# An expert's row is added one mark after its dot product instead of two

## The chip, the cores and the metric

The kernel runs on one core of a Trainium2 chip. The metric is the device time of one execution in microseconds (us). The kernel before takes 4650.1 us, the median of three runs (4648.79 to 4662.62).

## The reference, cut to what matters

One layer of an encoder trunk: a mixing part (a recurrent group and a window attention, over chunks of 64 frames), then a residual, then a product-key expert layer in which every token picks 16 experts for each of 8 heads, 128 in all, of 16384:

```
q = (t @ w_q) -> top 16 of each half's 128 scores -> best 16 of their sums: expert, gate = softmax(best)
u = take(down, expert)                          # 128 rows of 1024 for each token
act = gelu(einsum('thed,td->the', u, t))        # the dot product
vv = take(up, expert)
out = einsum('the,thed->td', gate * act, vv)    # the add: coefficient times row
x = x + out;  y = RMSNorm(x)
```

There are 1152 tokens: 1024 of a prompt and 128 of eight running streams. The table of the experts holds a down row and an up row side by side, 8 KB for an expert in float32.

## The kernel before, in words

**Tiles.** Tokens go in 9 tiles of 128, a token on each partition. After the input projection and the mixing of a first tile alone, a loop of 8 iterations does two things at a time on the same engines: the mixing and the routing (choice of experts) of tile t + 1, and the expert layer of tile t. After the loop the expert layer of the last tile stands alone.

**A slot.** The expert layer of a tile is 128 slots; slot s is the s-th expert of each of the 128 tokens. For a slot GpSimd gathers 128 rows of 8 KB, 1.05 MB, into one of 8 buffers (`RING = 8`, L1397). VectorE takes the dot product of the down half with the token (L1462). ScalarE makes the coefficient: gelu (L1406) and the gate (L1409). Then the up half, times the coefficient, is added to the tile's sum: either by VectorE in one instruction (L1472), or by TensorE with a diagonal matrix of the coefficient that ScalarE makes (L1416) and four matmul records (L1435). Which slots VectorE adds is the list `ON_VECTOR`, made from the shares in `STAGES`. The buffer is free when the add is over; GpSimd issues the gathers strictly in the order of the slots and waits, before slot s, for the add of slot s - 8.

**Marks.** The order on each engine is written out by hand. The mixing and routing code of each engine calls `slots.upto(m)` at numbered places, marks 1 to 71. `SLOTS_UPTO[m]` says how many slots belong to the marks up to m, 1 to 3 for a mark. At mark m VectorE does the dots of mark m (lag 0) and then its adds of mark m - `ADD_LAG`; ScalarE makes the coefficients and diagonals of mark m - 1; TensorE does its adds of mark m - `ADD_LAG`. So the marks fix where the expert work stands among the other instructions of the same engine, and each engine runs its own instructions in that order, waiting on semaphores.

**Stages of a tile.** Marks 1 to 7: token shift, low-rank projections, decays (L733 to L773 on VectorE, L894 to L918 on TensorE). Marks 8 to 16: products of the factors and five steps of an inverse (L935 to L978; VectorE adds each step's result, L796). Marks 17 to 21: four chunk transitions (TensorE L1008 to L1012, VectorE L814, ScalarE L692, in which ScalarE's copy of chunk n stands ahead of its next mark). Marks 22 to 28: four state steps and the group norm. Marks 29 to 37: attention, a head at a mark (VectorE L863 to L868, ScalarE exp L705 and copy L708, TensorE L1077, L1093, L1108). Marks 38 to 49: output projection and expert queries with weights that are streamed in (L1168, L1185). Marks 50 to 71: the choice of the experts, on VectorE alone (L1217 to L1291).

Of the kernel before, what the change touches and what calls it, by code (L numbers as in the profile page):

```python
# [94 lines left out]
def project(nc, A, C):  # L95

    with ExitStack() as ctx:
# [143 lines left out]
        def _(pe):  # L241
# [67 lines left out]
          (59, 17, 0.0),  # L309
          (67, 13, 0.0),  # L310
          (71, 6, 0.3))
ADD_LAG = 2


def stage_tables():
# [8 lines left out]
    for s in range(SLOTS):  # L324
        mark = min(next(m for m, n in enumerate(upto) if n > s) + ADD_LAG, MARKS)
        owed += share[mark]
# [11 lines left out]
class Experts:  # L338
# [18 lines left out]
    def finish(self):  # L357
        self.upto(MARKS + ADD_LAG)
        assert all(n == SLOTS for n in self.done)
        self.last()  # L360
# [40 lines left out]
def mix_and_route(nc, A, C):  # L401
# [4 lines left out]
    with ExitStack() as ctx:  # L406
# [957 lines left out]
        with ExitStack() as own:  # L1364
# [36 lines left out]
            def experts_scalar(act, t):  # L1401
                def coefficients(slots):

                    for s in slots:
                        act.wait_ge(dotted.sem, dotted.due(t, s + 1))
                        act.activation(coef[:, s:s + 1], coef[:, s:s + 1], ACT.Gelu).then_inc(gelued.sem, 1)  # L1406
                    for s in slots:
                        act.wait_ge(gelued.sem, gelued.due(t, s + 1))
                        act.activation(coef[:, s:s + 1], coef[:, s:s + 1], ACT.Copy, scale=gate_c[:, s:s + 1])\  # L1409
                           .then_inc(coefs.sem, 1)  # L1410
                    for s in slots:
                        if s in ON_PE:
                            n = ON_PE.index(s)
                            act.wait_ge(coefs.sem, coefs.due(t, s + 1))
                            act.wait_ge(pe_used.sem, pe_used.due(t, n + 1))
                            act.activation(diag[:, n % DIAGS, :], ident[:, :], ACT.Copy, scale=coef[:, s:s + 1])\  # L1416
                               .then_inc(diags.sem, 1)

                def last():
                    act.wait_ge(ssq2_ready.sem, ssq2_ready.due(t, 1))  # L1420
                    act.activation(stat[:, 3:4], stat[:, 3:4], ACT.Sqrt).then_inc(std2_ready.sem, 1)
                    act.wait_ge(y_ready.sem, y_ready.due(t, 1))
                    act.dma_start(A["y"][bass.ds(t * P, P), :], y_out).then_inc(y_stored.sem, 16)

                return Experts((coefficients, 1), last=last)

            def experts_tensor(pe, t):
                def add(slots):
# [9 lines left out]

                return Experts((add, ADD_LAG), last=lambda: None)

# [10 lines left out]
            def experts_vector(dve, t):  # L1451
# [42 lines left out]

                return Experts((dots, 0), (add, ADD_LAG), last=last)

# [26 lines left out]
            @block.scalar  # L1523
            def _(act):
                act.sem_inc(tile_end.sem, 1)
                with act.Fori(0, T) as t:
                    slots = experts_scalar(act, t)
                    mix_scalar(act, t + 1, m, slots)
                    route_scalar(act, t + 1, slots)
                    act.sem_inc(tile_end.sem, 1)  # L1530
                    slots.finish()
                experts_scalar(act, T).finish()
# [124 lines left out]
```

## Time and profile before

| | |
|---|---|
| median of three runs | 4650.1 us |
| the profiled execution: time / span | 4646.38 / 4644.6 us |
| busy: TensorE matmul, VectorE, ScalarE, GpSimd | 72%, 64%, 31%, 29% of the span |
| mean granted TensorE clock | 0.858 |
| bytes moved, mean rate | 1410.30 MB, 304 GB/s |
| gathers of expert rows (queue q0) | 1152 issues, 1208.03 MB, 67.0% of the 16 DMA engines' span |

PE is TensorE's matmuls, PEld its weight loads, DVE VectorE, ACT ScalarE, POOL GpSimd. Engine times are of one profiled execution. "A <- B" in a list of waits reads: A sat idle and B ended that. The granted clock is in parts of full speed (2.4 GHz); 0.50 is 1.2 GHz. The DMA share is the mean busy share of the core's 16 DMA engines.

### The profile page before, as it was taken

Reading aid. Unit: us, or ns where it says so; the run is one execution under the profiler, and the core shown is the slowest. Engines: PE = TensorE matmul, PEld = TensorE weight load, DVE = VectorE, ACT = ScalarE, POOL = GpSimd, SP = SyncE. Lnnn points to the kernel's source line nnn. Section 1 sums busy time; section 2 is a strip of 40 time slices with the busy share of each in tenths; the row PEclk is TensorE's granted clock in tenths of the full one; section 3 lists DMA queues with packets and bytes.
Section 4 is the critical chain, followed back from the end, with each engine's and each line's share of the span. In section 5 each row is a group of like instructions: output and inputs, shape, how many; then the busy total and the mean of one; then the engine's idle time right before and its main releaser. Section 6 shows DMA issues by size and latency. Waiting matters only on the chain.

```text
span 4644.6 us, 47848 instructions
## 1 busy us (share of the span) xinstructions
PE 3353.9 (72%) x13632; PEld 1869.8 (40%) x13632; DVE 2973.0 (64%) x6193; ACT 1426.4 (31%) x4142; POOL 1353.7 (29%) x1160
## 2 busy tenths in 40 slices
PE   9987728776877677757776777687767767776556
PEld 5546505342534253425343443354334424452122
DVE  1104267667766776777677767676867586759565
ACT  1002112523252325232423242334333333433122
POOL 0000013333333333333232333232323242324343
PEclk9997758898889797989898989789878988898778
DMA  4111447988898789878987898799879997989898
GB/s 178 59 63 36 127 163 294 359 357 318 322 369 357 301 319 365 352 297 326 372 351 289 342 371 343 274 358 382 342 278 362 356 358 267 365 344 368 317 381 364
DMA packets 228898, 1410.30 MB, mean 304 GB/s; under 512 B 34211, under 2 KB 40739, under 8 KB 77654
## 3 DMA queue, kind: packets, MB, share of 16 engines
q0 software_dynamic: 165888, 1208.03, 67.0%
q1 hardware_dynamic: 60102, 181.96, 10.3%
q10 hardware_dynamic: 2592, 16.66, 0.9%
q8 instruction: 128, 2.10, 0.2%
q14 instruction: 188, 1.54, 0.1%
HBM read 1387.39 MB, written 20.41 MB: 303 GB/s over the span
## 4 chain that ended last, share of the span: by engine, by line
DMA 31%; DVE 23%; PE 15%; issue 12%; ACT 4%; POOL 1%; DVEq 0%; POOLq 0%; ACTq 0%; SPq 0%
DMA ex_rows<-experts,ex_expert_c 22%; DMA mx_ex<-w_q 7%; PE mx_ps L1435 7%; DVE ex_rows L1462 6%; DVE ex_x2c L1472 4%; PE mx_ps L1185 2%; PE mx_ps L1168 1%; DVE mx_pqb L1285 1%; DMA mx_ex<-w_out 1%; DVE mx_fac L1286 1%; DVE mx_pqb L1283 1%; POOL ex_rows L1397 1%; ACT L1406 1%; DVE mx_fac L1233 1%; DVE mx_pqb L1225 1%
## 5 line engine op out<-in xcount | busy, mean ns | idle before, releaser
L1397 POOL DMA_INDIRECT ex_rows<-experts,ex_expert_c x1152 | 1348.9, 1171 | 3263.6 <-DVE ex_x2c L1472 1295.4
L1435 PE MATMUL mx_ps<-ex_rows,ex_diag 128*128 128x512 f32 x3132 | 1737.4, 702 | 516.3 <-ACT ex_diag L1416 479.5
L1462 DVE CUSTOM_DVE_ANT_0 ex_rows<-ex_rows,ex_tnc 128x1024 f32<-128x1024 f32 x1152 | 1391.6, 1223 | 754.3 <-DMA ex_rows<-experts,ex_expert_c 731.6
L1435 PEld LDWEIGHTS mx_ps<-ex_rows,ex_diag 128*128 128x128 f32 x3132 | 655.5, 222 | 1422.8 <-issue 940.9
L1406 ACT ACTIVATE ex_coef<-ex_coef 128x1 f32<-128x1 f32 x1152 | 208.1, 199 | 1255.0 <-DVE ex_coef L1462 1250.5
L1472 DVE SCALAR_TENSOR_TENSOR ex_x2c<-ex_rows,ex_coef,ex_x2c 128x1024 f32<-128x1024 f32 x369 | 473.1, 1282 | 144.9 <-ACT ex_coef L1409 143.3
L1416 ACT ACTIVATE ex_diag<-cn_ident,ex_coef 128x128 f32<-128x128 f32 x783 | 292.1, 397 | 24.4
L1409 ACT ACTIVATE ex_coef<-ex_coef,ex_gate_c 128x1 f32<-128x1 f32 x1152 | 279.2, 284 | 4.7
L260 PE MATMUL psP<-pj_w_in_sb,pj_hT 128*128 128x432 f32 x768 | 279.6, 526 | 0.0
L260 PEld LDWEIGHTS psP<-pj_w_in_sb,pj_hT 128*128 128x128 f32 x768 | 145.4, 190 | 130.1 <-issue 130.1
L229 DVE TENSOR_SCALAR pj_proj_sb<-psP,pj_rstd_a 128x432 f32<-128x432 f32 x27 | 18.0, 668 | 278.2 <-PE psP L260 243.8
L1406 ACT ACT_TABLE_LOAD x129 | 165.5, 1283 | 5.8 <-DVEq L1492 2.3
L1185 PE MATMUL mx_ps<-mx_arT,mx_fac 128*128 128x128 f32 x864 | 121.6, 305 | 37.7 <-DMA mx_fac<-w_q 27.5
L1185 PEld LDWEIGHTS mx_ps<-mx_arT,mx_fac 128*128 128x128 f32 x864 | 116.6, 219 | 48.2 <-DMA mx_fac<-w_q 30.6
L1093 PE MATMUL mx_ps<-cn_ident,mx_k 128*128 128x128 f32 x128 | 31.2, 331 | 143.7 <-ACT mx_k L705 139.4
L1141 ACT ACTIVATE mx_pqk<-mx_ps 128x512 f32<-128x512 f32 x36 | 21.5, 597 | 367.4 <-PEq L1189 367.4
L898 PE MATMUL mx_ps<-cn_ident,mx_lora 128*128 128x128 f32 x9 | 4.3, 475 | 165.1 <-ACT mx_lora L637 165.1
L971 PE MATMUL mx_ps<-mx_fac,mx_ex 128*128 128x128 f32 x416 | 65.6, 323 | 54.6 <-DVE mx_p_cur L796 54.6
L1218 DVE MAX8 mx_fac<-mx_pqk 128x8 f32<-128x128 f32 x144 | 28.7, 279 | 114.1 <-ACT mx_pqk L1145 114.1
L1185 PE MATMUL mx_ps<-mx_arT,mx_ex 128*128 128x128 f32 x576 | 73.2, 281 | 34.9 <-DMA mx_ex<-w_q 32.7
L1462 DVE DVE_READ_ACCUMULATOR2_ANT ex_coef<- 128x1 f32 x1152 | 94.9, 82 | 0.0
L1093 PEld LDWEIGHTS mx_ps<-cn_ident,mx_k 128*128 128x128 f32 x128 | 15.9, 157 | 196.1 <-ACT mx_k L705 182.2
(297 smaller groups left out, 4109.8 us busy)
## 6 DMA issues: line engine op xcount, KB each, us to landing
mx_fac<-w_q SPq DMA_DIRECT2D x54, 512.0 KB
mx_ex<-w_out SPq DMA_DIRECT2D x36, 512.0 KB
mx_ex<-w_q SPq DMA_DIRECT2D x36, 512.0 KB
ex_rows<-experts,ex_expert_c POOLq DMA_INDIRECT x1152
mx_p_cur<-w_q SPq DMA_DIRECT2D x27, 512.0 KB
mx_xs<-w_q SPq DMA_DIRECT2D x27, 512.0 KB
proj_rows<-pj_proj_sb ACTq DMA_DIRECT2D x9, 1296.0 KB, 4.7
mx_p_cur<-proj_rows SPq DMA_DIRECT2D x9, 1296.0 KB, 7.8
```

What stands on the lines that cost most here:

```text
L260: last = pe.matmul(psP[:, g, 0:PG], hT[:, par, k, :], w[:, k, g * PG:(g + 1) * PG], start=k == 0, stop=k == KC - 1)
L971: last = pe.matmul(ps[:, 2 + h // 4, (h % 4) * P:(h % 4 + 1) * P], pw[:, i % 2, h, :], powT(h), start=True, stop=True)
L1093: last = pe.transpose(ps[:, m["prT_bank"][d], n * P:(n + 1) * P], m["sc"][d][:, n * P:(n + 1) * P], ident[:, :])
L1168: last = pe.matmul(bank(2 + n), aT[:, k, :], w[:, n * 512:(n + 1) * 512], start=k == 0, stop=k == KC - 1)
L1185: last = pe.matmul(ps[:, 2 + g, j * P:(j + 1) * P], w[:, k, :], aT[:, k, :], start=k == 0, stop=k == KC - 1)
L1397: pool.indirect_dma_start(rows[:, s % RING, :], None, A["experts"], bass.IndirectOffsetOnAxis(expert_c[:, s:s + 1], 0))\
L1406: act.activation(coef[:, s:s + 1], coef[:, s:s + 1], ACT.Gelu).then_inc(gelued.sem, 1)
L1409: act.activation(coef[:, s:s + 1], coef[:, s:s + 1], ACT.Copy, scale=gate_c[:, s:s + 1])\
L1416: act.activation(diag[:, n % DIAGS, :], ident[:, :], ACT.Copy, scale=coef[:, s:s + 1])\
L1435: last = pe.matmul(bank(6 + c), diag[:, n % DIAGS, :], up[:, r, c * 512:(c + 1) * 512], start=n == 0, stop=n == len(ON_PE) - 1)
L1462: dve.tensor_tensor_reduce(out=down[:, r, :], in0=down[:, r, :], in1=tnc[:, :], scale=1.0, scalar=0.0, op0=ALU.mult, op1=ALU.add, accum_ou ...
L1472: dve.scalar_tensor_tensor(out=x2c[:, :], in0=up[:, r, :], scalar=coef[:, s:s + 1], in1=x2c[:, :], op0=ALU.mult, op1=ALU.add)\
```

## The change

The lag of the adds falls from 2 to 1, and the lag of the coefficients, 1 as before, gets a name. On VectorE and TensorE the add of a slot of mark m - 1 now stands at mark m. `ON_VECTOR` is made with the same lag, so the list is redrawn: 40 slots instead of 41, mostly shifted by one slot (9, 11, 13 ... become 10, 12, 14 ...). At the end of a tile one mark less is left over behind mark 71.

```diff
-ADD_LAG = 2
+COEF_LAG, ADD_LAG = 1, 1
...
-                return Experts((coefficients, 1), last=last)
+                return Experts((coefficients, COEF_LAG), last=last)
```

## Rows read from the trace of the kernel before

**Rows 1.** The page: the last chain by line; two groups (busy us, mean ns | idle before).
```profile
DMA ex_rows<-experts,ex_expert_c 22%; DMA mx_ex<-w_q 7%; PE mx_ps L1435 7%; DVE ex_rows L1462 6%; DVE ex_x2c L1472 4%; PE mx_ps L1185 2%; PE mx_ps L1168 1%; DVE mx_pqb L1285 1%; DMA mx_ex<-w_out 1%; DVE mx_fac L1286 1%; DVE mx_pqb L1283 1%; POOL ex_rows L1397 1%; ACT L1406 1%; DVE mx_fac L1233 1%; DVE mx_pqb L1225 1%
...
L1462 DVE CUSTOM_DVE_ANT_0 ex_rows<-ex_rows,ex_tnc 128x1024 f32<-128x1024 f32 x1152 | 1391.6, 1223 | 754.3 <-DMA ex_rows<-experts,ex_expert_c 731.6
...
L1472 DVE SCALAR_TENSOR_TENSOR ex_x2c<-ex_rows,ex_coef,ex_x2c 128x1024 f32<-128x1024 f32 x369 | 473.1, 1282 | 144.9 <-ACT ex_coef L1409 143.3
```

**Rows 2.** Waits of the whole run: us in total, times, longest us.
```profile
DVE ex_rows L1462 <- DMA ex_rows<-experts,ex_expert_c: 731.6, 437, 5.6
```

**Rows 3.** One tile, by stage: length, busy us (instructions), clock, DMA share, GB/s.
```profile
2018.90:2065.40 46.50, 27.25 (x63) 11.53 (x64) 34.43 (x48) 20.52 (x50) 9.00 (x8) 0.75 0.56 210
2065.40:2136.00 70.60, 57.68 (x318) 42.80 (x317) 47.79 (x62) 21.29 (x69) 21.65 (x21) 0.90 0.82 307
2136.00:2166.60 30.60, 26.29 (x276) 17.19 (x274) 24.53 (x57) 7.37 (x28) 11.88 (x11) 0.94 0.94 350
2166.60:2210.10 43.50, 30.26 (x102) 15.38 (x101) 32.07 (x51) 14.23 (x52) 18.17 (x16) 0.92 0.89 333
2210.10:2276.20 66.10, 43.36 (x109) 20.68 (x110) 39.53 (x81) 41.84 (x92) 17.03 (x17) 0.79 0.89 355
2276.20:2306.00 29.80, 22.39 (x56) 9.35 (x54) 22.35 (x33) 9.99 (x24) 11.34 (x10) 0.99 0.98 383
2306.00:2363.70 57.70, 43.92 (x309) 38.49 (x310) 24.92 (x47) 11.66 (x39) 10.70 (x10) 0.95 0.82 330
2363.70:2458.00 94.30, 69.31 (x131) 26.71 (x130) 91.60 (x294) 27.07 (x99) 43.34 (x33) 0.89 0.96 374
```

**Rows 4.** Pieces of the last chain in the attention: start, us, what.
```profile
2202.33 11.51 DMA ex_rows<-experts,ex_expert_c
...
2217.37 0.16 DVE mx_ast L868
...
2267.45 0.17 DVE mx_ast L868
```

**Rows 5.** VectorE's waits: windows 2065.4:2136, :2166.6, :2210.1, :2276.2, :2363.7 (two rows).
```profile
DVE ex_rows L1462 <- DMA ex_rows<-experts,ex_expert_c: 21.1, 12, 4.0
...
DVE ex_rows L1462 <- DMA ex_rows<-experts,ex_expert_c: 6.4, 7, 1.4
...
DVE ex_rows L1462 <- DMA ex_rows<-experts,ex_expert_c: 9.7, 8, 2.4
...
DVE ex_rows L1462 <- DMA ex_rows<-experts,ex_expert_c: 23.5, 13, 2.8
...
DVE ex_x2c L1472 <- ACT ex_coef L1409: 17.6, 2, 11.6
DVE ex_rows L1462 <- DMA ex_rows<-experts,ex_expert_c: 12.5, 7, 2.5
```

**Rows 6.** Timeline, PE, marks 2 and 3: start, us, instruction [idle before].
```profile
2029.61 0.48 PE L898 MATMUL mx_ps<-cn_ident,mx_lora 128*128 128x128 f32 x1 [17.52 <-ACT mx_lora L637]
...
2031.96 5.50 PE L1435 MATMUL mx_ps<-ex_rows,ex_diag 128*128 128x512 f32 x8 [1.45 <-ACT ex_diag L1416]
2037.30 1.02 PE L904 MATMUL mx_ps<-cn_w2a,mx_loraT 128*128 128x512 f32 x2
```

**Rows 7.** Timeline of the chunk transitions, one round: VectorE's step, ScalarE's diagonal.
```profile
2154.89 1.76 DVE L814 SCALAR_TENSOR_TENSOR cn_G<-cn_ident,mx_pc,mx_ps 64x64 f32<-64x64 f32 x8
...
2158.31 0.40 ACT L1416 ACTIVATE ex_diag<-cn_ident,ex_coef 128x128 f32<-128x128 f32 x1
```

**Rows 8.** Timeline of one head of the attention: TensorE's adds, ScalarE's diagonal.
```profile
2235.41 3.70 PE L1435 MATMUL mx_ps<-ex_rows,ex_diag 128*128 128x512 f32 x8
...
2236.28 0.40 ACT L1416 ACTIVATE ex_diag<-cn_ident,ex_coef 128x128 f32<-128x128 f32 x1
```

**Rows 9.** The last tile's expert layer, its beginning, columns as in Rows 3.
```profile
4310.00:4350.00 40.00, 18.27 (x20) 5.86 (x20) 18.55 (x26) 5.06 (x24) 12.42 (x12) 0.63 0.69 254
```

**Rows 10.** Waits of VectorE in the last tile's expert layer, window 4278.3:4640.
```profile
DVE ex_rows L1462 <- DMA ex_rows<-experts,ex_expert_c: 145.8, 96, 5.4
```

## The prediction, made before the changed kernel was run

> **What bounds the kernel now.** I read the page's last chain first: gathers of expert rows are its largest part, 22% [rows 1]. The list of waits says what that is: VectorE stands 731.6 us in front of a dot product whose row has not landed, 437 times, 1.7 us each [rows 2]. Since GpSimd issues a gather only when the buffer's old row has been added, the ring of 8 buffers is a loop: add, free, gather, land, dot, add. A gather is a long step of it, 11.51 us in a piece of the chain in the attention [rows 4]. Next I cut one tile into its stages [rows 3]. VectorE's row waits lie in marks 8 to 49: 21.1, 6.4, 9.7, 23.5 and 12.5 us in the five windows, 73.2 us a tile [rows 5]. Marks 50 to 71 have none to speak of: VectorE is busy 91.6 of 94.3 us. And the DMA engines are not full while VectorE waits: their share is 0.82 and 0.89 in the two largest of those stages, and they move up to 383 GB/s in another [rows 3]. Rows are late because they are asked for late.
>
> **What the change does to the loop.** A mark holds about two slots. With a lag of 2 a buffer is held through two marks after its dot; of 8 buffers four to five hold rows that wait for their add, so the gather for the second slot of mark m + 1 goes out only when mark m's adds are done. With a lag of 1 it goes out a mark earlier. A head's mark lasts 66.1 / 9 = 7.3 us [rows 3], and one wait averages 23.5 / 13 = 1.8 us, 4.0 at most [rows 5]. A mark earlier covers each of them, so nearly all 73 us of row waits go. No bytes are added or saved, no gather is added; VectorE has 40 adds a tile instead of 41 and TensorE 88 instead of 87.
>
> What is late next is the question, since the adds now need coefficients of the same mark: ScalarE makes those of mark m - 1 at its own mark m, behind its own mixing work. With a lag of 2 they had been ready a mark before. Behind a waiting VectorE add stand the mixing instructions of that mark; behind a waiting TensorE add stand the products for the mixing, and ScalarE and VectorE wait for these. On VectorE the dots come first (two of 1.22 us [rows 1]) and hide most of it. On TensorE nothing does. I went through a tile stage by stage, and put TensorE's add of a slot at 1.9 us (half of the 3.70 for two) [rows 8].
>
> Marks 1 to 7: **+6**. The adds of slots 0 and 1 (5.50 us) now stand in front of the transposes at L898, not behind, and wait for the diagonals that came at 2031.96; L898 starts near 2037.3 instead of 2029.61. Then come 0.9 us of transposes, 0.6 of ScalarE's copy, 1.2 of coefficients and the add of slot 2 (1.9), and L904 starts near 2041.8 instead of 2037.30: +4.5 [rows 6]. The add of slot 9 in front of the factors' transposes adds 1.9. No row waits pay for it here. Bounds +3 and +8.
>
> Marks 8 to 16: **-9**. Row waits of 21.1 us go [rows 5], but TensorE is busy 57.7 of 70.6 us [rows 3], and after each step of the inverse it must now wait for ScalarE's two copies and the diagonal, 1.3 to 1.9 us in about four marks, and 4 us at mark 8. 21 less 12 is 9. Bounds 0 and -16.
>
> Marks 17 to 21: **+6**. TensorE used to run its four transitions ahead. Now its adds of a mark need the diagonal that ScalarE makes behind the copy for the chunk before: from the end of L814 (2156.65) to the end of the diagonal (2158.71) are 2.1 us [rows 7]. Then an add of 1.9, a transition of 1.8, and L814 of 1.76: a round of 7.6 us, where VectorE alone needs two dots, an add (1.28) at most [rows 1] and L814, up to 5.5. Three rounds of +2 are 6; the 6.4 us of row waits gone are already in VectorE's figure. Bounds 0 and +10.
>
> Marks 22 to 28: **-5**. ScalarE runs free behind the dots here, so nothing new is coupled; of 9.7 us of row waits half comes back, as TensorE's adds and state steps follow each other. Bounds -1 and -8.
>
> Marks 29 to 37: **-9**. Of 23.5 us of row waits, part goes into TensorE's new wait: it began its adds at 2235.41, and the diagonal of the same mark was ready at 2236.68, 1.3 us later [rows 8]; the table load and exp that ScalarE does behind it run beside the adds. A head took 7.15 us (2217.37 to 2267.45, seven of them [rows 4]), of which 23.5 / 9 = 2.6 were row waits; 1.3 of them comes back in every head whose adds end last, and up to 1.9 where two slots stand on TensorE. I take 1.0 gained in each of nine marks. Bounds -3 and -18.
>
> Marks 38 to 49: **-5**. 12.5 us of row waits, but the DMA share is 0.98 in the first window [rows 3], where weights are streamed; a gain is only that two gathers (1.05 MB at 383 GB/s, 2.7 us each) were done before. The adds of slots 84 to 89 follow ScalarE's query copies now as before (17.6 us of waits [rows 5]); one more of them waits, hidden by VectorE's later wait for the last scores; without this cover it costs two dots, 2.4 us. Bounds 0 and -8.
>
> Marks 50 to 71: **0**. VectorE-bound; one add less (1.3), one TensorE add more at the very end (1.9). Bounds -1 and +1.
>
> Sum of a tile: 6 - 9 + 6 - 5 - 9 - 5 + 0 = -16; eight tiles -128 us. **The last tile** has no mixing, so the order on TensorE and ScalarE is the same; only VectorE's adds come a mark sooner. It loses 145.8 us in row waits [rows 10], but most of that is the gathers' own transfer: idle DMA time is 0.31 x 40 = 12.4 us in its first 40 us [rows 9]. I take 12, bounds 4 and 20. Together -140: 4646.4 - 140 = 4506 for the profiled execution; the median of before lies 3.7 higher, so 4510.
>
> **The rivals.** *Slower.* The new wait of TensorE for the same mark's diagonal takes over in marks 2 to 37, and the gaps pull its clock down. The same eight matmuls of two slots took 5.50 us behind an idle stretch and 3.70 in a busy one [rows 6, 8], 0.9 us a slot; 48 slots are on TensorE up to mark 38, 43 us a tile if all ran at 1.2 GHz. My sum has +28 given back against it: 12 within marks 8 to 16, 6 in marks 1 to 7, 6 in 17 to 21, 4 in the attention. From 16 us more a tile on, the gain is gone; at 32 more (two thirds of the cold clock's price) it is +16 a tile: 4646 + 128 - 12 + 4 = 4766. For it: TensorE is busy 82 to 86% in marks 8 to 21 [rows 3]. Against: the gaps that row waits make now are longer than the new ones (1 to 2 us), and the granted clock is 0.90 to 0.94 there [rows 3]. The Trainium skill (TensorE: Matmul & The Clock Gate, Part 1: The HAM clock gate) says that the throttled clock is the default and that activity releases it; by that rule the short new gaps would have to keep it throttled for this rival, and the trace agrees with the rule in that the 5.50 us stand behind a long idle stretch.
>
> *Much faster.* TensorE and ScalarE have slack enough, and half of the row waits of marks 8 to 49 come back with nothing in their place: -36 a tile, -20 in the last: 4646 - 288 - 20 + 4 = 4342. For it: no engine but VectorE is full for long. Against: the rounds above.
>
> *No change.* The rows land earlier only in order, since the transfers are the limit: 0.94 to 0.98 share in three stages [rows 3]. Then only marks 8 to 16 and 29 to 37 have anything to give, and the start takes it: 4640. Or the change doesn't do what it says: where an add waits for its coefficient anyway, as in marks 43 to 48, it moves nowhere; if that held everywhere the time would be 4650. VectorE waits for a coefficient only there [rows 5], so I doubt it.
>
> **How the numbers follow.** My forecast 0.62, much faster 0.13, no change 0.12, slower 0.13. A measurement of this kernel tells about 0.3% (14 us) from no change. The bounds of the stages together, as independent errors, are some 14 us a tile, 110 us in all: the likeliest case alone is 4400 to 4620. The range reaches up through the no-change case and a little into the faster one, 4370 to 4645, and leaves out most of the slower case and half of the faster one. Faster by over 0.3%: 0.62 + 0.13 + 0.02 = 0.77; within: 0.10; slower: 0.13.
>
> **What would show it.** VectorE's row waits fall from 73 us a tile to under 20; "PE L1435 <- ACT ex_diag" grows in marks 2 to 21; L904 starts 4 to 5 us later after L733; the windows of marks 1 to 7 and 17 to 21 are longer, those of 8 to 16 and 29 to 37 shorter, 50 to 71 equal. The last tile's first windows show a DMA share near 1. I am wrong if row waits stay (the transfers are the limit), or if TensorE's waits for the diagonals cost more than the row waits did.

## The result, and the profile after

The changed kernel takes 4719.7 us, the median of four runs (4715.7 to 4721.0), beside 4654.1 for the kernel before (now also four runs, 4648.8 to 4662.6): a ratio of 1.0138, 95% interval 1.0119 to 1.0157. It is slower by 66 us, where I forecast 140 us less. The page first: its last chain by line, and the groups of the adds and dots (busy us, mean ns | idle before).

```profile
PE 32%; DVE 22%; DMA 12%; ACT 10%; issue 9%; POOL 0%; DVEq 0%; ACTq 0%; POOLq 0%; SPq 0%; PEldq 0%
...
L1435 PE MATMUL mx_ps<-ex_rows,ex_diag 128*128 128x512 f32 x3168 | 1851.8, 734 | 994.6 <-ACT ex_diag L1416 988.7
...
L1462 DVE CUSTOM_DVE_ANT_0 ex_rows<-ex_rows,ex_tnc 128x1024 f32<-128x1024 f32 x1152 | 1374.4, 1222 | 255.1 <-DMA ex_rows<-experts,ex_expert_c 233.8
...
L1472 DVE SCALAR_TENSOR_TENSOR ex_x2c<-ex_rows,ex_coef,ex_x2c 128x1024 f32<-128x1024 f32 x360 | 462.0, 1283 | 384.1 <-ACT ex_coef L1409 383.2
```

Against [rows 1, 2]: the waits for rows fell from 731.6 to 233.8 us, as forecast. VectorE's waits for coefficients grew from 143.3 to 383.2 us; the chain, led by DMA before, is now led by TensorE. TensorE's wait for diagonals, 988.7 us, is 479.5 on the page of before. The same tile as in [rows 3], cut at the same marks (the two windows of marks 38 to 49 are one here, and the last one reaches to the next tile's first dot):

```profile
2054.40:2106.90 52.50, 28.97 (x57) 12.00 (x58) 35.80 (x51) 20.61 (x51) 8.46 (x8) 0.73 0.52 201
2106.90:2178.70 71.80, 60.41 (x321) 42.84 (x320) 46.92 (x62) 21.03 (x69) 24.48 (x23) 0.93 0.82 303
2178.70:2222.80 44.10, 29.09 (x262) 18.02 (x260) 24.26 (x59) 7.39 (x29) 10.87 (x11) 0.77 0.68 270
2222.80:2262.00 39.20, 30.94 (x110) 16.17 (x110) 31.55 (x51) 12.87 (x46) 14.36 (x14) 0.87 0.88 338
2262.00:2327.80 65.80, 46.82 (x117) 20.93 (x118) 39.41 (x82) 43.21 (x99) 23.16 (x20) 0.82 0.95 375
2327.80:2409.20 81.40, 65.96 (x362) 47.35 (x362) 45.33 (x76) 21.36 (x62) 18.97 (x17) 0.95 0.91 358
2409.20:2521.30 112.10, 74.35 (x141) 28.68 (x139) 97.14 (x303) 30.80 (x106) 44.28 (x38) 0.86 0.95 374
```

Marks 17 to 21 stand out: 44.1 us for 30.6, the clock at 0.77 for 0.94, the DMA share at 0.68 for 0.94. In that window VectorE waits for the transitions and TensorE for the diagonals (us, times, longest):

```profile
DVE cn_G L814 <- PE mx_ps L1012: 19.7, 4, 6.5
...
PE mx_ps L1435 <- ACT ex_diag L1416: 13.2, 4, 3.9
```

One round of it in the timeline (start, us, instruction [idle before]); rows of ScalarE, TensorE and VectorE put in order of time:

```profile
2191.68 1.76 DVE L814 SCALAR_TENSOR_TENSOR cn_G<-cn_ident,mx_pc,mx_ps 64x64 f32<-64x64 f32 x8 [6.47 <-PE mx_ps L1012]
...
2193.47 0.77 ACT L692 ACTIVATE cn_H<-mx_ps 64x256 f32<-64x256 f32 x2 [7.00 <-DVE cn_G L814]
...
2195.09 0.40 ACT L1416 ACTIVATE ex_diag<-cn_ident,ex_coef 128x128 f32<-128x128 f32 x1
...
2195.54 3.54 PE L1435 MATMUL mx_ps<-ex_rows,ex_diag 128*128 128x512 f32 x4 [3.91 <-ACT ex_diag L1416]
...
2200.83 1.76 DVE L814 SCALAR_TENSOR_TENSOR cn_G<-cn_ident,mx_pc,mx_ps 64x64 f32<-64x64 f32 x8 [3.78 <-PE mx_ps L1012]
...
2204.70 3.78 PE L1435 MATMUL mx_ps<-ex_rows,ex_diag 128*128 128x512 f32 x4 [3.91 <-ACT ex_diag L1416]
...
2210.46 1.76 DVE L814 SCALAR_TENSOR_TENSOR cn_G<-cn_ident,mx_pc,mx_ps 64x64 f32<-64x64 f32 x8 [4.25 <-PE mx_ps L1012]
```

It is a closed loop: VectorE's state map (1.76), ScalarE's copy, coefficients and diagonal (2.10, to 2195.54), TensorE's add of one slot (3.54), the transition behind it (1.75, to 2200.83): 9.15 us, and 9.63 the next time. In the kernel before, the transitions ran ahead of it: the state map of [rows 7] starts with no wait in front.

For all kernels below, the same cut was made by the start of the first dot of each stage. The table gives the mean of tiles 2 to 8 in us, and the last tile's expert layer; profiled executions.

| marks | 1-7 | 8-16 | 17-21 | 22-28 | 29-37 | 38-49 | 50-71 | tile | last |
|---|---|---|---|---|---|---|---|---|---|
| before | 47.0 | 71.0 | 31.6 | 40.1 | 65.9 | 87.3 | 109.7 | 452.5 | 353.9 |
| after | 53.0 | 71.0 | 44.7 | 39.2 | 67.2 | 80.2 | 110.8 | 466.2 | 313.7 |
| e1 VectorE alone | 47.2 | 61.1 | 27.8 | 35.7 | 62.8 | 83.3 | 110.8 | 428.8 | 314.7 |
| e2 TensorE alone | 53.1 | 75.0 | 47.0 | 44.9 | 66.5 | 85.6 | 111.1 | 483.3 | 354.6 |
| e3 list alone | 47.4 | 69.1 | 32.9 | 44.8 | 66.7 | 85.0 | 110.6 | 456.4 | 358.0 |
| e4 last tile alone | 46.8 | 71.6 | 32.1 | 40.8 | 66.2 | 86.7 | 109.6 | 453.7 | 315.7 |
| e5 TensorE two in 17-21 | 53.1 | 71.0 | 27.1 | 37.6 | 67.8 | 80.1 | 110.6 | 447.3 | 313.9 |
| e9 gaps filled | 53.0 | 71.2 | 38.1 | 39.2 | 67.8 | 79.9 | 110.8 | 459.9 | 314.7 |
| e6 coefficients same mark | 46.5 | 57.2 | 30.0 | 35.3 | 62.0 | 80.6 | 111.1 | 422.8 | 314.6 |
| e14 coefficients alone | 44.9 | 71.5 | 32.0 | 40.5 | 69.1 | 87.7 | 109.3 | 455.1 | 356.8 |
| e7 VectorE alone, old list | 47.1 | 54.7 | 28.7 | 35.1 | 63.6 | 85.6 | 109.4 | 424.3 | 314.0 |
| e10 e6 and old list | 44.7 | 57.6 | 27.5 | 36.1 | 61.7 | 85.9 | 109.3 | 422.8 | 314.5 |
| e12 e10, TensorE two in 17-21 | 45.2 | 57.4 | 33.8 | 35.7 | 61.5 | 86.3 | 109.4 | 429.3 | 314.7 |
| e13 e12, one gap filled | 44.2 | 57.6 | 26.9 | 36.1 | 61.6 | 85.9 | 109.4 | 421.6 | 315.7 |

Before to after, the seven tiles give +13.7 each, the first (470.9 to 483.3) +12.4 and the last -40.2: +68 in all, and the two spans differ by 69.2. The time before the first dot, which no edit touches, is not in the table; it took 638 to 656 us in these executions, so a difference of some 15 us between two spans can come from there.

### The profile page after: what moved, and what is told of

Same layout as the page of the kernel before. It is cut to its first block, busy times and chain, and to the rows that moved or that the text cites. A ratio compares the mean times of both kernels' runs of the same rounds, so it can differ in the third digit from the quotient of the medians.

```text
span 4713.8 us, 47921 instructions
## 1 busy us (share of the span) xinstructions
PE 3427.2 (73%) x13668; PEld 1891.3 (40%) x13668; DVE 2944.2 (62%) x6184; ACT 1421.6 (30%) x4151; POOL 1338.9 (28%) x1160
## 4 chain that ended last, share of the span: by engine, by line
PE 32%; DVE 22%; DMA 12%; ACT 10%; issue 9%; POOL 0%; DVEq 0%; ACTq 0%; POOLq 0%; SPq 0%; PEldq 0%
PE mx_ps L1435 19%; DMA ex_rows<-experts,ex_expert_c 7%; DVE ex_rows L1462 7%; PE mx_ps L1185 3%; ACT L1406 2%; ACT ex_diag L1416 2%; ACT ex_coef L1409 2%; DMA mx_fac<-w_q 2%; PE mx_ps L1168 2%; DVE mx_pqb L1285 1%; DVE mx_fac L1286 1%; PE mx_ps L971 1%; DMA mx_ex<-w_q 1%; DVE mx_pqb L1283 1%; ACT ex_coef L1406 1%
## 5 line engine op out<-in xcount | busy, mean ns | idle before, releaser
L1435 PE MATMUL mx_ps<-ex_rows,ex_diag 128*128 128x512 f32 x3168 | 1851.8, 734 | 994.6 <-ACT ex_diag L1416 988.7
L1397 POOL DMA_INDIRECT ex_rows<-experts,ex_expert_c x1152 | 1334.0, 1158 | 3346.0 <-PE mx_ps L1435 1694.4
L1462 DVE CUSTOM_DVE_ANT_0 ex_rows<-ex_rows,ex_tnc 128x1024 f32<-128x1024 f32 x1152 | 1374.4, 1222 | 255.1 <-DMA ex_rows<-experts,ex_expert_c 233.8
L1435 PEld LDWEIGHTS mx_ps<-ex_rows,ex_diag 128*128 128x128 f32 x3168 | 687.4, 231 | 1962.8 <-ACT ex_diag L1416 1077.5
L1472 DVE SCALAR_TENSOR_TENSOR ex_x2c<-ex_rows,ex_coef,ex_x2c 128x1024 f32<-128x1024 f32 x360 | 462.0, 1283 | 384.1 <-ACT ex_coef L1409 383.2
L814 DVE SCALAR_TENSOR_TENSOR cn_G<-cn_ident,mx_pc,mx_ps 64x64 f32<-64x64 f32 x320 | 70.0, 280 | 172.4 <-PE mx_ps L1012 171.7
L796 DVE TENSOR_TENSOR mx_p_cur<-mx_p_cur,mx_ps 128x1024 f32<-128x1024 f32 x44 | 53.6, 1219 | 146.1 <-PE mx_ps L978 146.1
L692 ACT ACTIVATE cn_H<-mx_ps 64x256 f32<-64x256 f32 x80 | 30.2, 378 | 271.2 <-DVE cn_G L814 270.7
L676 ACT ACTIVATE mx_fac<-mx_ps 128x1024 f32<-128x1024 f32 x35 | 35.8, 1023 | 190.3 <-PE mx_ps L974 155.5
L191 ACT ACTIVATE pj_proj_sb<-psP,pj_rstd_a 128x432 f32<-128x432 f32 x27 | 16.8, 620 | 248.9 <-PE psP L260 212.9
```

Of the source, the lines that this page charges most:

```text
L796: dve.tensor_tensor(X, X, blocks(banks(0, 2), P), ALU.add).then_inc(x_ready.sem, 1)
L814: ins = dve.scalar_tensor_tensor(out=G[s, n % 4, q, s], in0=ident2[s, :], scalar=pc[s, q, b:b + 1], in1=ps[s, GB[n % 4], q * HD:(q + 1) * HD],
L1397: pool.indirect_dma_start(rows[:, s % RING, :], None, A["experts"], bass.IndirectOffsetOnAxis(expert_c[:, s:s + 1], 0))\
L1435: last = pe.matmul(bank(6 + c), diag[:, n % DIAGS, :], up[:, r, c * 512:(c + 1) * 512], start=n == 0, stop=n == len(ON_PE) - 1)
L1462: dve.tensor_tensor_reduce(out=down[:, r, :], in0=down[:, r, :], in1=tnc[:, :], scale=1.0, scalar=0.0, op0=ALU.mult, op1=ALU.add, accum_ou ...
L1472: dve.scalar_tensor_tensor(out=x2c[:, :], in0=up[:, r, :], scalar=coef[:, s:s + 1], in1=x2c[:, :], op0=ALU.mult, op1=ALU.add)\
```

## The experiments

Ratios are to the kernel before, run on the same chip beside each, with 95% intervals.

**Which engine's adds?** The first three are, with the changed kernel, all four pairs of lags on the new list.

```diff
# e1: TensorE two marks behind, VectorE one
-COEF_LAG, ADD_LAG = 1, 1
+COEF_LAG, ADD_LAG, TENSOR_LAG = 1, 1, 2
...
-                return Experts((add, ADD_LAG), last=lambda: None)
+                return Experts((add, TENSOR_LAG), last=lambda: None)
# e2: VectorE two marks behind, TensorE one
-COEF_LAG, ADD_LAG = 1, 1
+COEF_LAG, ADD_LAG, VECTOR_LAG = 1, 1, 2
...
-                return Experts((dots, 0), (add, ADD_LAG), last=last)
+                return Experts((dots, 0), (add, VECTOR_LAG), last=last)
# e3, in the kernel before: only the list is made with lag 1
-        mark = min(next(m for m, n in enumerate(upto) if n > s) + ADD_LAG, MARKS)
+        mark = min(next(m for m, n in enumerate(upto) if n > s) + 1, MARKS)
# e4, in the kernel before: VectorE one mark behind in the last tile alone
-                experts_vector(dve, T).finish()
+                experts_vector(dve, T, 1).finish()
```

> VectorE adds one mark behind its dots, TensorE still two behind; the list is that of the changed kernel. Theory A (TensorE's new wait for the diagonal of the mark before, ahead of the mixing products, and the slower clock behind it, cost more than the row waits gave back): marks 1 to 7 and 17 to 21 go back to about 47 and 32 us, TensorE's waits for ex_diag fall from 989 to about 480 us, row waits lie between 234 and 732 us, about 450, since the slots on VectorE free their buffers earlier; the last tile keeps its 40 us. Time 4560 to 4620. Theory B (VectorE's own adds, whose waits for coefficients grew from 143 to 383 us, are the cost): the loop's loss stays, 4700 to 4720. Theory C (the redrawn list): stays too, about 4720.

> TensorE's adds one mark behind, VectorE still two behind; the list is that of the changed kernel. Theory A: TensorE's waits for ex_diag stay near 990 us, marks 17 to 21 stay at 44 us, the last tile goes back to 354 us: 4750 to 4800. Theory B: VectorE's waits for ex_coef fall to about 140 us and the loop goes back to its old time, 4640 to 4670. Theory C: the loss stays, 4740 to 4760 with the last tile's 40 us gone; A and C are told apart by the run with the list alone.

> The list of VectorE's slots as in the changed kernel (40 of 128, drawn at one mark), both lags still two. Theories A and B: within 10 us of before, 4645 to 4665, as only which engine adds a slot differs. Theory C (the list decides): 4740 or more in the loop, since the last tile's gain would be missing.

> The kernel before, with VectorE's adds one mark behind in the last tile alone, where no mixing runs beside the experts. All theories of the loop expect the loop unchanged. If the 40 us that the last tile lost in the changed kernel come from VectorE's earlier adds there: 4610 to 4620. If they come from the state in which the loop leaves the ring, or from the other list: 4645 to 4655. My forecast for the last tile was -12 us: 4642.

Measured: e1 4413.9 us, 0.9504 (0.9468 to 0.9539); e2 4900.7, 1.0535 (1.0514 to 1.0556); e3 4688.6, 1.0073 (1.0050 to 1.0096); e4 4616.0, 0.9926 (0.9891 to 0.9961). Both halves are far larger than I expected. With VectorE one behind, TensorE's move from two to one costs 4719.7 - 4413.9 = 306 us; with VectorE two behind, 4900.7 - 4688.6 = 212. VectorE's move gains 275 and 181. So A holds against B, and the change is a gain and a loss that nearly cancel; the list adds some 35 to 40 us, which A did not expect (+4.7 in marks 22 to 28, +4.1 in the last tile), but which is far from C's 4740 or more. The pages of e1, then e2:

```profile
L1435 PE MATMUL mx_ps<-ex_rows,ex_diag 128*128 128x512 f32 x3168 | 1738.2, 696 | 479.4 <-ACT ex_diag L1416 471.9
L1462 DVE CUSTOM_DVE_ANT_0 ex_rows<-ex_rows,ex_tnc 128x1024 f32<-128x1024 f32 x1152 | 1383.7, 1222 | 455.0 <-DMA ex_rows<-experts,ex_expert_c 432.0
```

```profile
L1435 PE MATMUL mx_ps<-ex_rows,ex_diag 128*128 128x512 f32 x3168 | 1877.8, 742 | 1089.2 <-ACT ex_diag L1416 1083.2
...
L1462 DVE CUSTOM_DVE_ANT_0 ex_rows<-ex_rows,ex_tnc 128x1024 f32<-128x1024 f32 x1152 | 1383.4, 1223 | 564.3 <-DMA ex_rows<-experts,ex_expert_c 542.7
```

TensorE's waits for diagonals follow its own lag (472 against 1083 us), and so does the time. The kernel with more row waits (432 us, against 234 in the changed one) is 306 us the faster: row waits are not the price. e4 shows that the last tile's 40 us come from VectorE's earlier adds there (353.9 to 315.7 us, the loop as before).

**Where TensorE's loss lies, and what part of it is the clock.** e5 undoes one stage; e9 keeps everything and fills the waits of that stage.

```diff
# e5
-                return Experts((add, ADD_LAG), last=lambda: None)
+                return Experts((add, lambda m: 2 if 17 <= m <= 21 else 1), last=lambda: None)
# e9, in mix_tensor
                 slots.upto(18 + n)
                 transition(n)
+                for _ in range(3 if n < 3 else 0):
+                    pe.matmul(bank(GB[n + 1]), ident[:, :], bc[:, 0:512], start=True, stop=True)
```

> The changed kernel, but in marks 17 to 21 TensorE's adds stand two marks behind again; everywhere else one. In these marks the changed kernel takes 44.7 us a tile and the run with TensorE two behind 27.8. Theory A, local form (in these marks a transition waits for the add, the add for the diagonal, the diagonal for ScalarE's copy of the chunk before, that for VectorE's state map, so that the four transitions lose their run ahead): the stage falls to 28 to 32 us, 13 to 17 us a tile, nothing else changes: 4580 to 4620. Theory A, spread form (each stage in which TensorE waits costs about the same, and what is saved here is waited for in marks 22 to 28): 4670 to 4700. If the ring is what matters there (buffers held a mark longer in marks 17 to 21), row waits come back in marks 17 to 28 and the gain is under 40 us: above 4680.

> The changed kernel, with three more matmuls of the size of an add's (128 by 512, constants into a bank that the next transition overwrites) behind each of the first three transitions of marks 18 to 20, where TensorE waits 3 to 4 us for a diagonal. The added work is 9 matmuls of about 0.97 us at 2.4 GHz a tile, 8.7 us, and does not count in the result. If the length of the rounds comes from the order alone (wait for the chain through ScalarE), filling a wait changes little: the stage stays at 43 to 47 us, 4715 to 4740. If half of it is the slow clock behind the waits (an add took 3.5 to 3.8 us there against 1.9), the adds go back to 1.9 us, the granted clock of the stage rises from 0.76 to above 0.9, and the stage falls by 4 to 6 us a tile: 4670 to 4690.

Measured: e5 4574.3 us, 0.9825 (0.9797 to 0.9853); e9 4670.7, 1.0035 (1.0024 to 1.0046). e5 takes 17.6 us out of the one stage and leaves the others within 1.6 us: the local form holds, with a little more than the 13 to 17 us that I expected, and this stage alone was 145 of the 306 us. e9 issues more work and is 49 us faster than the changed kernel: the stage goes from 44.7 to 38.1 us. The groups of TensorE's adds in marks 17 to 21 of before, after and e9 (count: shortest/median/longest ns of one):

```profile
L1435 PE MATMUL mx_ps<-ex_rows,ex_diag x24: 592/592/1061, 2140.6 to 2164.4; 128*128 128x512 f32 x24
```

```profile
L1435 PE MATMUL mx_ps<-ex_rows,ex_diag x22: 592/938/1223, 2178.4 to 2216.9; 128*128 128x512 f32 x22
```

```profile
L1437 PE MATMUL mx_ps<-ex_rows,ex_diag x22: 592/592/697, 2169.4 to 2203.0; 128*128 128x512 f32 x22
```

And the window of the stage in e9 (columns as in [rows 3]):

```profile
2169.70:2207.10 37.40, 30.76 (x280) 18.19 (x278) 24.21 (x58) 7.37 (x28) 9.86 (x10) 1.00 0.80 317
```

With the waits filled the granted clock is 1.00 (0.77 after) and an add's record is back at 592 ns; in three other tiles of e9 the clock of the stage is 0.95. VectorE's state maps of this tile show the rounds with the clock held (start, us):

```profile
2182.72 1.77 DVE L814 SCALAR_TENSOR_TENSOR cn_G<-cn_ident,mx_pc,mx_ps 64x64 f32<-64x64 f32 x8 [6.54 <-PE mx_ps L1012]
2190.32 1.76 DVE L814 SCALAR_TENSOR_TENSOR cn_G<-cn_ident,mx_pc,mx_ps 64x64 f32<-64x64 f32 x8 [2.23 <-PE mx_ps L1012]
2197.92 1.76 DVE L814 SCALAR_TENSOR_TENSOR cn_G<-cn_ident,mx_pc,mx_ps 64x64 f32<-64x64 f32 x8 [2.23 <-PE mx_ps L1012]
2205.34 1.76 DVE L814 SCALAR_TENSOR_TENSOR cn_G<-cn_ident,mx_pc,mx_ps 64x64 f32<-64x64 f32 x8 [2.04 <-PE mx_ps L1012]
```

They take 7.60, 7.60 and 7.42 us, where the changed kernel's take 9.15, 9.63 and 10.52. So of the stage's 16.9 us over e1, 6.6 are the clock that falls in the waits, and 10.3 the order.

**Is it the diagonal of the same mark?** e6 leaves both adds one mark behind and lets ScalarE make the coefficients a mark earlier; e14 moves the coefficients alone, with the adds two behind.

```diff
# e6
-COEF_LAG, ADD_LAG = 1, 1
+COEF_LAG, ADD_LAG = 0, 1
# e14, in the kernel before
-                return Experts((coefficients, 1), last=last)
+                return Experts((coefficients, 0), last=last)
```

> The changed kernel, but ScalarE makes the coefficients and diagonals of a mark's dots in the same mark, ahead of its mixing work of that mark, instead of one mark behind; adds stay one mark behind the dots. The diagonals of an add are then ready a mark before it, as in the kernel before. Theory A (TensorE's adds wait for diagonals made in their own mark): TensorE's waits for ex_diag fall from 989 to under 600 us, marks 17 to 21 go back to about 32 us and marks 1 to 7 to about 48; ScalarE now waits for the dots of its own mark and its copies come up to 1.2 us later: 4480 to 4580. Rival (an add ahead of the mixing products costs wherever it stands, diagonal ready or not, by its own length): marks 17 to 21 stay above 40 us, 4690 to 4720. If ScalarE's new wait for dots is worse than what it cures: above 4720.

> The kernel before (both adds two marks behind), but ScalarE makes coefficients in the mark of the dots instead of one behind. Theory A (with two marks the diagonals are ready a mark before the adds anyway; the coefficients' place matters only where an add waits for its own mark): row waits stay near 730 us, TensorE's waits for ex_diag stay near 480 us or fall a little, 4630 to 4665. Rival (ScalarE's earlier place in itself is what made the run with coefficients in the same mark fast): a gain of over 100 us here too, under 4550.

Measured: e6 4372.8 us, 0.9395 (0.9372 to 0.9419), better than I expected; e14 4658.7, 0.9999 (0.9978 to 1.0021), as A expects. The adds of e6 stand exactly where the changed kernel has them, and the order on TensorE and VectorE is the same; only ScalarE's is another. The page of e6, and then three of its stages (marks 8 to 16, 17 to 21, 29 to 37):

```profile
L1435 PE MATMUL mx_ps<-ex_rows,ex_diag 128*128 128x512 f32 x3168 | 1788.6, 712 | 640.1 <-ACT ex_diag L1416 629.3
...
L1472 DVE SCALAR_TENSOR_TENSOR ex_x2c<-ex_rows,ex_coef,ex_x2c 128x1024 f32<-128x1024 f32 x360 | 462.0, 1283 | 141.5 <-ACT ex_coef L1409 140.7
```

```profile
1987.10:2044.30 57.20, 53.60 (x316) 39.55 (x315) 46.74 (x62) 20.79 (x64) 22.80 (x21) 0.97 0.88 337
2044.30:2073.50 29.20, 27.21 (x267) 17.48 (x266) 24.27 (x58) 8.71 (x33) 12.52 (x10) 0.88 1.00 387
...
2108.80:2169.40 60.60, 46.57 (x120) 21.16 (x120) 39.62 (x82) 42.90 (x94) 22.39 (x20) 0.86 1.01 409
```

All five stages of marks 1 to 37 fall by 4 to 15 us against after, and the waits for diagonals and coefficients are at 629 (I had said under 600) and 141 us. It is the same-mark coefficient that the change paid for, not the place of the adds. In the attention the transfers are now the limit (share 1.01, 409 GB/s).

**Combinations.** e7 is e1 with the list of before (41 slots on VectorE), e10 is e6 with it; e12 is e10 with TensorE two behind in marks 17 to 21; e13 is e12 with two more matmuls ahead of one wait.

```diff
# e7 and e10: the list keeps lag 2
-        mark = min(next(m for m, n in enumerate(upto) if n > s) + ADD_LAG, MARKS)
+        mark = min(next(m for m, n in enumerate(upto) if n > s) + LIST_LAG, MARKS)
# e13, in mix_tensor
             slots.upto(17)
+            for _ in range(2):
+                pe.matmul(bank(5), ident[:, :], bc[:, 0:512], start=True, stop=True)
             pe.wait_ge(x_ready.sem, x_ready.due(t, m["applied"]))
```

> VectorE one mark behind, TensorE two, with the list of the kernel before (41 of 128 slots on VectorE) in place of the redrawn one (40). With both lags at two the redrawn list alone cost 40 us. Theory (the list costs through buffers that TensorE's adds hold in marks 22 to 28, 40.1 against 44.8 us): with VectorE one mark behind that stage takes 35.7 us already, most of the cost is gone: 4390 to 4415. If the cost of the list adds to the rest: 4370 to 4380.

> Coefficients in the mark of the dots, both adds one mark behind, and the list of the kernel before (41 slots on VectorE). With VectorE alone one mark behind the old list was worth 30 us (4384 against 4414), 6 us a tile of it in marks 8 to 16. If it is worth the same here: 4340 to 4350. If it was worth something only where TensorE holds its buffers two marks: 4365 to 4380.

> As the run with coefficients in the same mark and the old list, and TensorE's adds two marks behind in marks 17 to 21. There the run with coefficients in the same mark took 30.0 us a tile, the one with TensorE two behind in these marks 27.1. If the stage alone counts: 20 to 25 us less than its neighbour in this call. If the ring pays for it in marks 22 to 28: within 10 us of it.

> As the run with the old list and TensorE two behind in marks 17 to 21, with two more matmuls (128 by 512, constants into a bank that a later transition overwrites, 1.94 us at 2.4 GHz, which do not count in the result) in front of TensorE's wait for the last step of the inverse. In that run TensorE waited 2.4 us there once, its granted clock then stood at 0.50 from 2054 to 2078 us although it was busy without a break, and the stage took 38.0 us in one tile, 33.8 in the mean, against 27.5 in its neighbour without the two marks. If the clock behind this one wait is the loss: granted clock 1.00 through the stage, 27 to 28 us, 6 us a tile back, 4335 to 4360. If the longer hold of the buffers is the loss (row waits, or TensorE's later adds): 4380 to 4410.

Measured: e7 4384.4 us, 0.9427 (0.9396 to 0.9457); e10 4368.3, 0.9368 (0.9318 to 0.9418); e12 4392.6, 0.9417 (0.9378 to 0.9456); e13 4365.1, 0.9377 (0.9350 to 0.9404). The old list is worth 30 us where TensorE holds its buffers two marks (e7 against e1; the time lies between the two ranges that I gave), and nothing that can be told in e10 against e6. e12 missed: I expected 20 to 25 us less than e10, and it was 24 more, by the medians. Its stage of marks 17 to 21 took 32 us in six tiles and 38.0 in two, where e5 had 27. In one of these, in windows of 3 us (marks 17 to 21 begin at 2050.6; columns as in [rows 3]):

```profile
2045.00:2048.00 3.00, 3.00 (x19) 2.16 (x18) 3.00 (x4) 0.20 (x1) 0.58 (x1) 1.00 1.02 391
2048.00:2051.00 3.00, 0.57 (x6) 0.38 (x5) 3.00 (x5) 0.90 (x4) 0.60 (x1) 1.00 0.99 396
2051.00:2054.00 3.00, 3.00 (x21) 2.67 (x19) 3.00 (x5) 1.10 (x5) 1.37 (x2) 0.58 0.78 265
...
2063.00:2066.00 3.00, 3.00 (x45) 2.47 (x45) 0.00 (x0) 0.00 (x0) 1.28 (x2) 0.50 0.00 0
...
2075.00:2078.00 3.00, 3.00 (x5) 1.29 (x4) 2.97 (x6) 1.35 (x6) 0.12 (x1) 0.50 1.01 418
2078.00:2081.00 3.00, 3.00 (x46) 1.72 (x47) 0.77 (x1) 0.59 (x2) 2.06 (x2) 0.87 0.46 120
```

TensorE's only wait from 2046 to 2053 (us, times, longest):

```profile
PE mx_ps L987 <- DVE mx_p_cur L797: 2.4, 1, 2.4
```

One wait of 2.4 us stands ahead of some 27 us at 0.50, in which TensorE is busy 3.00 of every 3.00 us. e13 puts two matmuls (1.88 us in its trace) into that wait, and the same stage reads:

```profile
2027.60:2054.20 26.60, 25.35 (x270) 16.46 (x271) 24.34 (x59) 8.77 (x34) 11.82 (x10) 1.00 0.91 353
```

1.00 in all eight tiles of the loop and 26.9 us in the mean: e12's loss was the clock behind this wait, not the buffers. The run's time went down by less than its stages promised, 4365 where I expected 4335 to 4360, since e12's profiled run (4415.3 us) lies 23 us above its median. e6, e10 and e13 can't be told apart: all three are some 6% faster than the kernel before and 7% faster than the changed one.

## Why the prediction was wrong, step by step

**What bounds the kernel** was read right: the row waits were a matter of when rows are asked for, and they went away (731.6 to 233.8 us; without the last tile, from 73 to 16 us a tile). Two terms of the sum failed: the gain was taken from the length of those waits, and the give-back from short waits of TensorE at the full clock. My -16 a tile is 44 us gained from row waits less 28 given back to TensorE's wait for the diagonal of the same mark. e6 keeps the adds where the change puts them and takes that wait away, so it measures both. The gain is 29.7 us a tile (before against e6), because TensorE in marks 8 to 16 and the transfers in the attention become the limit first. The give-back is 43.4 (after against e6), 14.7 of it in marks 17 to 21, where I had 6: there the clock fell, 6.6 us by e9, which my sum had put at nothing. So a tile is 13.7 us longer and not 16 shorter. By engine, VectorE's half gives -24 us (e1 against before) and TensorE's takes +37 (after against e1).

**Marks 1 to 7, +6:** +6.0. The timeline of TensorE (start, us) shows the order that I described: adds first, L898 behind them, then slot 2's add, then L904. The +4.5 in it was right.

```profile
2067.38 6.18 PE L1435 MATMUL mx_ps<-ex_rows,ex_diag 128*128 128x512 f32 x8 [22.26 <-ACT ex_diag L1416]
2073.40 0.27 PE L898 MATMUL mx_ps<-cn_ident,mx_lora 128*128 128x128 f32 x1
...
2075.44 1.98 PE L1435 MATMUL mx_ps<-ex_rows,ex_diag 128*128 128x512 f32 x4 [1.55 <-ACT ex_diag L1416]
2077.26 1.02 PE L904 MATMUL mx_ps<-cn_w2a,mx_loraT 128*128 128x512 f32 x2
```

**Marks 8 to 16, -9:** 0.0. I set 21 us of row waits against 12 given back. With the give-back removed (e6) the stage gains 13.8, not 21: TensorE is then busy 53.6 of 57.2 us, and in that window VectorE waits for no row, but 10.4 us for TensorE: another bound is met before all row waits are worth anything. The give-back was about what I took, 13.8 (after against e6).

**Marks 17 to 21, +6:** +13.1. The loop was named, and its order was priced right: with the waits filled (e9) the rounds take 7.60, 7.60 and 7.42 us, as the 7.6 that I put, and the stage is 6.5 us longer than before. The other 6.6 us are the clock, which this term left out. The rounds of the changed kernel take 9.15, 9.63 and 10.52 us. Of the first one's four terms three were right (2.1, 1.8 and 1.76 forecast; 2.10, 1.75 and 1.76 measured); the add was put at the 1.9 us of a busy stretch [rows 8] and took 3.54, and 3.78 in the next round, at the lower clock. I had argued that the new gaps are 1 to 2 us, shorter than the row waits of before; they were 3.9.

**Marks 22 to 28, -5:** -0.9; with VectorE alone -4.4. Something was coupled after all: in after TensorE waits 9.3 us for diagonals in that window, 5.5 in before, and without the same-mark wait (e6) the stage gains 4.8.

**Marks 29 to 37, -9:** +1.3. The gross term was too large: e6 gains only 3.9 here, because the transfers fill up (share 1.01) and VectorE still waits 16.3 us for rows in that window. The row hinted at it: a share of 0.89 [rows 3] leaves some 0.11 x 66.1 = 7.3 us, and I took 9 with a bound of 18.

**Marks 38 to 49, -5:** -7.1, within its bounds. **Marks 50 to 71, 0:** +1.1, just outside its bound of +1.

**The last tile, -12:** -40.2, far outside my bounds of 4 and 20. I took the idle DMA time of its first 40 us [rows 9] for that of the whole. Five more of its windows, of the kernel before (the first three) and after (the others):

```profile
4360.00:4400.00 40.00, 23.39 (x34) 8.64 (x35) 23.34 (x33) 8.39 (x37) 14.63 (x14) 0.79 0.91 338
4400.00:4440.00 40.00, 25.45 (x39) 9.26 (x37) 22.43 (x33) 8.25 (x38) 16.78 (x15) 0.74 0.93 354
4440.00:4480.00 40.00, 27.55 (x40) 10.45 (x41) 22.07 (x32) 8.58 (x39) 13.71 (x15) 0.70 0.94 358
```

```profile
4430.00:4470.00 40.00, 25.66 (x37) 9.14 (x38) 29.47 (x41) 9.01 (x41) 19.51 (x17) 0.71 1.01 419
4470.00:4510.00 40.00, 25.76 (x43) 8.96 (x43) 26.97 (x38) 9.58 (x42) 17.92 (x16) 0.80 1.01 420
```

At 420 GB/s a window at 338 has room for 8 us, one at 358 for 6; over the seven windows from 4280 to 4560 it is some 40 us. The share hides it (0.94 at 358 GB/s); the rate shows it.

**The rival.** "Slower" named the mechanism and priced it at 4766; its chance of 0.13 was too low, and its price too clock-heavy. The clock was measured only in marks 17 to 21: 6.6 us a tile of the 16.9 there. In marks 8 to 16 the granted clock rose (0.93, 0.90 before) while the gain was lost, so there the clock is not what took it.

**Still open:** why the redrawn list costs 35 to 40 us with both lags at two. e3 has its 4.7 us in marks 22 to 28, e7 against e1 gets 6.4 back in marks 8 to 16, and e10 against e6 shows nothing.

## What to carry to other kernels

When a step is pulled forward on two engines, price each engine by itself, and pull its producer forward with it: here the consumers' move alone lost 66 us and the consumers' with the producer's gained 280. A wait that is the longest in the list may be worth less than its length, if the engine behind it or the transfers are nearly full; take its worth from what the next bound leaves. And on TensorE a wait can cost twice: behind waits of 3.9 us in marks 17 to 21, and of 2.4 us in e12, the work ran at the lower clock, while in marks 8 to 16, with 11.2 us of waits of up to 2.4 us, the clock stayed at 0.93.

## What the runs showed of the hardware

TensorE's granted clock fell to 0.50 (1.2 GHz) behind a single wait of 2.4 us, and stayed there for some 27 us of unbroken work (e12): products of 64 columns, adds of one slot at a time, transitions; it rose near the end of a run of adds of two slots. Two such runs of two slots each in e12's timeline (start, us), at the end of the stretch at 0.50 and behind it:

```profile
2073.29 6.42 PE L1436 MATMUL mx_ps<-ex_rows,ex_diag 128*128 128x512 f32 x8
...
2084.97 3.70 PE L1436 MATMUL mx_ps<-ex_rows,ex_diag 128*128 128x512 f32 x8
```

The Trainium skill (TensorE: Matmul & The Clock Gate, Part 1: The HAM clock gate) says that the throttled clock is the default and that activity releases it; these rows show an engine that counts as busy and is not released for 27 us. In another tile of the same run the clock was back some 10 us after a wait of 2.4 us at the same place, during an add of one slot; the stage's clock was 0.84 there and its time 32 us, against 0.64 and 38. So the same wait can cost much more in one tile than in the next. Filling it with matmuls that nobody reads (e9, e13) was worth its issue.
